# The keys' norm over full-width tiles in an eight-core decoder trunk

**Profile.** How to read it: one execution, slowest core, us unless ns; L and a number is a source line. 1 busy time by engine, 2 the same in 40 slices (tenths; PEclk the granted TensorE clock), 3 DMA queues, 4 the chain that set the end, 5 groups by cost and what they waited for, 6 DMA issues and landing times. The chain is left out here.

```text
span 471.2 us, 9736 instructions; the slowest of 8 cores (468.7 to 471.2 us)
## 1 busy us (share of the span) xinstructions
PE 461.5 (98%) x3932; PEld 454.2 (96%) x3932; DVE 302.5 (64%) x652; ACT 195.3 (41%) x402; POOL 128.3 (27%) x160
## 2 busy tenths in 40 slices
PE   7999999999999999999999999999999999999997
PEld 7999999999999999999999999877999999999997
DVE  3975998669999999999843414674016655654000
ACT  4867757553554444444654325646242000010000
POOL 1524211224444444444011011222023333321000
PEclk9999999999999999999999999999999999999999
DMA  7999545645555655555555554541567999999820
GB/s 200 332 337 336 186 155 177 184 156 191 176 195 181 190 180 180 179 180 183 185 187 189 188 185 138 178 164 62 179 198 240 292 297 285 308 287 301 294 79 17
DMA packets 28268, 96.03 MB, mean 204 GB/s; under 512 B 3136, under 2 KB 5056, under 8 KB 28224
## 3 DMA queue, kind: packets, MB, share of 16 engines
q1 hardware_dynamic: 27936, 95.12, 62.7%
q10 hardware_dynamic: 288, 0.30, 0.4%
HBM read 94.87 MB, written 0.54 MB: 202 GB/s over the span
## 5 line engine op out<-in xcount | busy, mean ns | idle before, releaser
L1279 PE MATMUL banks<-h_hi,w_hi 128*128 128x260 f32 x512 | 147.1, 287 | 2.0 <-DVE w_lo L924 2.0
L1281 PE MATMUL banks<-h_hi,w_lo 128*128 128x260 f32 x512 | 145.3, 284 | 0.0
L1280 PE MATMUL banks<-h_lo,w_hi 128*128 128x260 f32 x512 | 145.2, 284 | 0.0
L851 DVE TENSOR_TENSOR w_lo<-w_raw,w_hi 128x1024 fp32r<-128x1024 f32 (+1 forms) x95 | 115.9, 1241 | 18.9 <-ACT w_hi L549 18.7
L488 POOL TENSOR_SCALAR tb<-zb,par 128x260 f32<-128x260 f32 (+1 forms) x88 | 83.5, 950 | 120.6 <-DVE zb L1061 116.6
L1279 PEld LDWEIGHTS banks<-h_hi,w_hi 128*128 128x128 f32 x512 | 97.0, 190 | 2.3 <-issue 2.2
L1280 PEld LDWEIGHTS banks<-h_lo,w_hi 128*128 128x128 f32 x512 | 97.1, 190 | 0.0
L1281 PEld LDWEIGHTS banks<-h_hi,w_lo 128*128 128x128 f32 x512 | 97.0, 189 | 0.0
L1284 PE MATMUL banks<-hq,w_raw 128*128 128x131 f32 (+1 forms) x832 | 96.9, 277 | 0.0
L1284 PEld LDWEIGHTS banks<-hq,w_raw 128*128 128x128 f32 x832 | 94.2, 190 | 0.7
L549 ACT ACTIVATE w_hi<-w_raw 128x1024 fp32r<-128x1024 f32 (+1 forms) x95 | 92.1, 1015 | 1.9 <-DMA w_raw<-w_stream 1.8
(11 more groups left out here) (158 smaller groups left out, 491.2 us busy)
## 6 DMA issues: line engine op xcount, KB each, us to landing
w_raw<-w_stream SPq DMA_DIRECT2D x175, 512.0 KB, 4.4
par<-x_t SPq DMA_DIRECT2D x3, 260.0 KB, 9.7
out_t<-par SPq DMA_DIRECT2D x8, 65.5 KB, 2.6
ws<-w_s SPq DMA_DIRECT2D x1, 512.0 KB, 17.4
bs<-b_s SPq DMA_DIRECT2D x1, 512.0 KB, 19.5
w_raw<-w_stream SPq DMA_DIRECT2D x2, 128.0 KB, 6.5
w_raw<-w_stream SPq DMA_DIRECT2D x1, 256.0 KB, 7.0
par<-conv SPq DMA_DIRECT2D x1, 240.0 KB, 17.9
```

Of the source, the lines that this page charges most:

```text
L851: nc.vector.tensor_tensor(w_lo[:, s, part], w_raw[:, s, part], w_hi[:, s, part].bitcast(F32), ALU.subtract).then_inc(lower_dve, 1)
L1279: nc.tensor.matmul(to, hi, m_hi, start=first, stop=False)
L1280: nc.tensor.matmul(to, hi, m_lo, start=False, stop=False)
L1281: mm = nc.tensor.matmul(to, lo, m_hi, start=False, stop=last)
```

**Timings so far.**

| what | value |
|---|---|
| time before, median of 2 runs | 475.47 us (474.7 to 476.24) |
| the profiled execution's own time | 473.22 us |
| its span, slowest core (core 4) | 471.2 us, cores 468.7 to 471.2 |
| TensorE busy | 461.5 us, 98% of the span |
| VectorE, ScalarE, GpSimd busy | 302.5, 195.3, 128.3 us |
| granted TensorE clock | 0.996 on core 4, 1.000 on the others |
| TensorE busy from 288 to 294 us | 6.00 of 6.00 us |
| TensorE busy from 294 to 300 us | 5.91 of 6.00 us |
| TensorE busy from 300 to 318 us | 16.26 of 18.00 us |

**Task.**

```python
def rms_norm(x, g):
    xf = x.astype(jnp.float32)
    y = xf * lax.rsqrt(jnp.mean(xf * xf, axis=-1, keepdims=True) + EPS)
    return (y * g.astype(jnp.float32)).astype(x.dtype)

def shared_kv(x, g_kv, w_kv, g_k):
    b, s, _ = x.shape
    kv = rms_norm(x, g_kv) @ w_kv
    k, v = jnp.split(kv, 2, axis=-1)
    k = rms_norm(k.reshape(b, s, N_KV_HEADS, HEAD_DIM), g_k)      # HEAD_DIM 64, N_KV_HEADS 4
    v = v.reshape(b, s, N_KV_HEADS, HEAD_DIM)
    return to_band(k), to_band(v)
```

**Modification.** The squares of the keys are no longer padded and are multiplied with a 128x128 matrix that holds ones in its two diagonal 64x64 blocks, so the product has each head's sum in all of that head's 64 rows, for all 260 tokens. ScalarE takes a logarithm and an exponential of it over both groups of columns (520), VectorE makes one Newton step at that width and then multiplies the keys. The sums over 12 columns, their root, and the spread by the identity are gone, and so is the wait for the spread; VectorE takes the second query group and the keys ahead of the lower part of the first query group.

```diff
+        head_ones = sb("head_ones", [P, P], F32)
+        eps_col = sb("eps_col", [P, 1], F32)
...
 # GpSimd
+            nc.gpsimd.memset(eps_col[:, :], EPS)
...
-            nc.gpsimd.memset(ksq[:, :, W:], 0.0).then_inc(ksq_padded, 1)
...
 # ScalarE
-            act.wait_ge(ksq_padded, 1)
             for t in range(2):
                 act.wait_ge(group_free, K0 + t + 1)
-                nc.scalar.activation(ksq[:, t, 0:W], kr[:, t, :], ACT.Square).then_inc(ksq_done, 1)
+                nc.scalar.activation(ksq[:, t, :], kr[:, t, :], ACT.Square).then_inc(ksq_done, 1)
             biases(4, 9)
-            seed(READ_K, small[:, 12, 0:3 * NKV], small[:, 13, 0:3 * NKV], small[:, 14, 0:3 * NKV])
+            act.wait_ge(ksum_full, 1)
+            nc.scalar.activation(kx[:, :, :], banks[:, LG_BANK:LG_BANK + 2, 0:W], ACT.Ln, bias=eps_col[:, :],
+                                 scale=1.0 / HD).then_inc(k_log_done, 1)
+            act.wait_ge(k_log_done, 1)
+            nc.scalar.activation(k_near[:, :, :], kx[:, :, :], ACT.Exp, scale=-0.5).then_inc(k_seeded, 1)
...
 # VectorE
+            link(nc.vector.memset(head_ones[:, :], 0.0))
+            for half in range(2):
+                rows = slice(half * HD, (half + 1) * HD)
+                last = nc.vector.memset(head_ones[rows, rows], 1.0)
+            last.then_inc(halves_set, 1)
...
-            def key_means():
-
-                dve.wait_ge(ksum_full, 1)
-                means(small[:, 13, 0:3 * NKV], banks[:, 7, 0:3 * NKV], 1.0 / HD, EPS)
-
-            def key_roots():
-                seeded(small[:, 12, 0:3 * NKV], small[:, 13, 0:3 * NKV], small[:, 14, 0:3 * NKV], READ_K, k_roots_done)
-
             def keys():
 
-                dve.wait_ge(k_spread, 1)
+                dve.wait_ge(k_seeded, 1)
+                link(nc.vector.scalar_tensor_tensor(out=kx[:, :, :], in0=banks[:, LG_BANK:LG_BANK + 2, 0:W],
+                                                    scalar=HD * EPS, in1=k_near[:, :, :], op0=ALU.add, op1=ALU.mult))
+                link(nc.vector.scalar_tensor_tensor(out=kx[:, :, :], in0=kx[:, :, :], scalar=-0.5 / HD,
+                                                    in1=k_near[:, :, :], op0=ALU.mult, op1=ALU.mult))
+                link(nc.vector.scalar_tensor_tensor(out=kx[:, :, :], in0=kx[:, :, :], scalar=1.5, in1=k_near[:, :, :],
+                                                    op0=ALU.add, op1=ALU.mult))
                 nc.vector.scalar_tensor_tensor(out=kx[:, :, :], in0=kr[:, :, :], scalar=par[:, COL_KG:COL_KG + 1],
-                                               in1=banks[:, LG_BANK:LG_BANK + 2, 0:W], op0=ALU.mult,
-                                               op1=ALU.mult).then_inc(kx_done, 1)
+                                               in1=kx[:, :, :], op0=ALU.mult, op1=ALU.mult).then_inc(kx_done, 1)
...
-            key_means()
             queries(0)
-            key_roots()
-            lower_q(0)
             queries(1)
             keys()
+            lower_q(0)
             lower_q(1)
             lower_k(0)
             lower_k(1)
...
 # TensorE
             def key_sums():
 
-                need(r_done, 3)
+                need(group_free, K0)
                 need(ksq_done, 2)
-                need(halves_set, 1)
-                for n in range(3):
-                    for t in range(2):
-                        mm = nc.tensor.matmul(banks[:, 7, n * NKV + 2 * t:n * NKV + 2 * t + 2],
-                                              ksq[:, t, n * P:(n + 1) * P], half_ones[:, :], start=True, stop=True)
+                need(halves_set, 2)
+                for t in range(2):
+                    mm = nc.tensor.matmul(banks[:, LG_BANK + t, 0:W], head_ones[:, :], ksq[:, t, :], start=True,
+                                          stop=True)
                 mm.then_inc(ksum_full, 1)
...
             stream(FIRST_TILE[QG0] + 6)
             key_sums()
-            stream(FIRST_TILE[QG0 + 1] + 4)
-            key_spread()
             after(QG0 + 1)
```

More of the change, by code:

```diff
@@ L127, in split_goal @@
     return min(SPLIT, c + min(LEAD, 1 + c // 3))
-READ_NORM = (1, 3, 4, 9)
-READ_V, READ_K, READ_Q = 2, 5, (6, 7, 8)
-SEED_AFTER = (READ_NORM[2], READ_K, *READ_Q, READ_NORM[3])
+READ_NORM = (1, 3, 4, 8)
+READ_V, READ_Q = 2, (5, 6, 7)
+SEED_AFTER = (READ_NORM[2], *READ_Q, READ_NORM[3])
 Q_BANKS = (2, 3, 0, 1, 2, 3, 0, 1)
@@ L288, in build @@
         kr = sb("kr", [P, 2, W], F32)
-        ksq = sb("ksq", [P, 2, 3 * P], F32)
+        ksq = sb("ksq", [P, 2, W], F32)
+        k_near = sb("k_near", [P, 2, W], F32)
         q_roots = sb("q_roots", [P, 3, NH + 1], F32)
@@ L322, in build @@
         halves_set = sem("halves_set")
-        ksq_padded = sem("ksq_padded")
         h_hi_done = sem("h_hi_done")
@@ L334, in build @@
         r_done = sem("r_done")
-        k_roots_done = sem("k_roots_done")
-        k_spread = sem("k_spread")
+        k_log_done = sem("k_log_done")
+        k_seeded = sem("k_seeded")
         step = sem("step")
@@ L1392, in values @@
                                     ident[:, :]).then_inc(vk_full, 1)
[L1394 to L1405, removed]
             def query_sums(i):
```

**Effect.** The edit hardly moved the run time (+0.2%).

The changed kernel takes 475.37 us (median of 43 runs), the kernel before in the same sessions 474.58 us (median of 42). The ratio is 1.002, with a 95% interval of 1.001 to 1.003: 0.8 us slower by the medians, 0.5 to 1.4 us by the interval. The profiled execution took 474.92 us; its slowest core is core 5, with a span of 472.7 us at a mean granted clock of 0.996.

A forecast was written before the change was run, and what follows sets the result against it. VectorE's longer key chain was taken to hold up the first logits, cancelling TensorE's spared 1.8 us. The earlier 475.47 us plus 0.4 us of delay gave 475.9 us, 8 times in 10 between 473.9 and 477.6 us.

The forecast's parts named there:

- TensorE is spared about 1.8 us and would come to the first logits at 294.0 us: Key norming between first query products: sums 1.26, spread 1.20 and wait 0.2 us go, new products cost 0.89 us.
- The keys will not be there yet, TensorE waits some 2 us, and its gain is gone: Ahead of the first logits: VectorE's four chained operations of 0.75 us finish kx at 295.1 us; logits start about 296.2.
- The keys 0.5 us later, the first logits 0.4 us later: At the first logits: kx at 295.1 us against 294.6 before, logits about 296.2 against 295.76.
- Behind them VectorE's first masking waits for ScalarE's biases, which slip as much, and most of it reaches the end: Behind the first logits: biases stand behind the keys' upper part, slip by 0.5 us, and most reaches the end.
- The new wait makes the granted clock fall, near 479 us: Query products: clock halves for several microseconds, still under 2% slower; the strongest way to over 2% slower, which got 0.01.
- the keys' term: The sum's only addition: 0.4 us, from first logits delayed by keys that are ready later.
- the clock's term: Query products: a granted clock fall after TensorE's new wait; named as a risk ending near 479 us, not summed.

**Why the prediction was right, and which terms it had wrong.**

The main cause of the loss of 0.8 us (475.37 against 474.58 us, ratio 1.002 with an interval of 1.001 to 1.003) is the granted clock. The spared TensorE work became an idle stretch of 2.01 us ahead of the first logits, and behind it the clock fell to its lower level (1.2 GHz) on some of the eight cores, at a cost of 1.1 to 2.7 us to each profiled core of the changed kernel that it hit. With TensorE kept busy there by four useless products, on the same chip, the ratio went from 1.0042 (1.0023 to 1.0062) to 1.0004 (0.9993 to 1.0014). The smaller part, 0.30 us, is on every core and comes from normed keys (kx) that are ready 0.29 us later. All starts below are counted from the first query product of their core.

- *TensorE is spared about 1.8 us and would come to the first logits at 294.0 us*: right. The new sums took 0.88 us, forecast 0.89, and with the wait taken away (the Newton step left out) the first logits came 1.91 us sooner than before (6.82 against 8.73 us).
- *The keys will not be there yet, TensorE waits some 2 us, and its gain is gone*: right, 2.01 us on every profiled core of the changed kernel. With 1.8 us of work put back into that stretch none of the logits behind it moved by more than 0.03 us on any of 16 profiled cores. The gain is not worthless upstream, though: it let VectorE begin on the keys 1.91 us sooner, and the three added VectorE operations, 2.19 us, used it up.
- *The keys 0.5 us later, the first logits 0.4 us later*: right in direction, too large. The keys were 0.29 us late. VectorE began 1.91 us sooner than before and not 1.8, its four operations took 2.95 us and not 3.0, and the forecast's own terms give 292.0 + 4 x 0.75 = 295.0 us where it says 295.1. The first logits were only 0.17 us late, because they came 1.06 us behind the keys and not 1.18 as before, when they followed TensorE's query products without a wait.
- *Behind them VectorE's first masking waits for ScalarE's biases, which slip as much, and most of it reaches the end*: right. Masking and second logits were 0.29 and 0.30 us late, and so was the output product. With the three VectorE operations of the Newton step left out the keys and the masking came 2.2 us sooner on all eight cores, and the second logits and the output product on six (two were slowed in between, at a granted clock of 0.81); with six biases moved ahead of the keys' upper part the masking came 1.1 us sooner with the keys unmoved.
- *The new wait makes the granted clock fall, near 479 us* stood as the way to a slower kernel, outside the sum. This is the step that missed: the sum gave the clock no term, and it happens in the likeliest case. The sum had 0.4 us, all of it from the late keys; measured were 0.30 us from those, and the rest of the 0.8, some 0.5 us, goes to the clock. The cost of a fall to the time was put at 3 to 4 us; on the cores that it hit it was 1.13 us in the first profiled execution, and 1.09 to 1.13 us on three cores and 2.71 us on a fourth in a second one, by the start of the third logits.

The forecast change was +0.4 us, the measured one +0.8: the keys' term was 0.1 us too large and the clock's term was missing. That the time came out below the forecast (475.37 against 475.9 us) though the loss was twice as large is luck: the kernel before has a median of 474.58 us over more runs instead of the 475.47 us that the sum started from. In nine runs on another occasion the changed kernel took 477.01 us, 2.55 us above the kernel before.

The Trainium skill, page "TensorE: Matmul & The Clock Gate", section "Part 1: The HAM clock gate", says that a monitor sets the share of the clock's pulses that the array gets by how busy it has been of late, and that the monitor keeps its own time whatever the kernel does. The traces fit this without showing the monitor: the very same wait of 2.01 us was followed by the lower clock on 1 core of 8 in one execution and on 4 of 8 in another. Whatever decides between the cores, a time set by the slowest of eight is hit more often than any one of them.

**What to carry to other kernels.**

TensorE at 98% busy does not show that TensorE sets the pace: look at whether its next fixed point stood behind another engine (here the second logits, 1.02 us behind VectorE's first masking before and after the change). There, work taken off TensorE counts only by what it lets the other engines begin sooner; the rest turns into idle time, and an idle stretch of 2 us can cost clock on top. The change is worth what it does to the other engines' chain (here the keys' readiness, passed on one to one: 1.91 us won, 2.19 us spent). Price the clock by its cost on one core and the chance that at least one of the cores is hit, since the slowest sets the time; it can be tested cheaply by filling the gap with work that nobody reads.

**What the runs showed of the hardware.**

- An idle stretch of 2.01 us on TensorE, behind hundreds of microseconds of dense products, was followed by the lower clock level on some cores: on 1 of 8 in one profiled execution of the changed kernel and 4 of 8 in another, and on none of 16 with four products in the stretch. Over all runs on that chip, 15 of 72 spans of a core had a mean clock of 0.993 or less, 1 of 96 with the added products, and 4 of 152 in the kernel before, whose waits on TensorE near there are at most 0.91 us.
- The clock also fell without such a stretch: ahead of the output product, behind products of 16 columns and with no wait over 0.18 us in the 6 us ahead of it, three of eight profiled cores had a granted clock of 0.72 to 0.75 from 324 to 330 us and started that product 0.6 to 0.8 us late.
- What followed the idle stretch ran at half pace for a while: on such a core the granted clock was 0.50 from 297 to 303 us, and 16 passes of 132 columns took 3.80 us; with the stretch filled it was 2.25 us with a wait of 0.21 us in it.
- One chip differed far more than this change: the kernel before took 518.55 us on it and 474.46 us on another; the execution profiled there had a mean clock of 0.86 on two of its cores and 0.95 on two others.
